# Expert rows gathered from two tables of 4 KB rows in place of one of 8 KB rows

## The edit

The table `uv` of 8 KB rows becomes two tables of 4 KB rows, and each item is gathered by two indirect DMAs, each with a semaphore of its own for each slot. The u gather waits for the dot product of the item six before, the v gather for its matmuls. The dot product waits for u alone, the matmuls also for v. To make room for six more semaphores, several that count single loads or stores are merged (`cb_in` with `n2_in`, `s_in` with `r_in`, `kv_out` with `y_out`), with the counts waited for adapted.

```diff
@@ gpsimd
+                picks = bass.IndirectOffsetOnAxis(ap=W["expert"][:, h % 3, g:g + 1], axis=0)
+                if e >= SLOTS:
+                    pool.wait_ge(S["e_dot"], e - SLOTS + 1)
+                pool.indirect_dma_start(out=W["uv"][:, e % SLOTS, 0:D], out_offset=None, in_=A["u"], in_offset=picks
+                                        ).then_inc(S["u_in"][e % SLOTS], 16)
                 if e >= SLOTS:
                     pool.wait_ge(S["e_y"], e - SLOTS + 1)
-                pool.indirect_dma_start(out=W["uv"][:, e % SLOTS, :], out_offset=None, in_=A["uv"],
-                                        in_offset=bass.IndirectOffsetOnAxis(ap=W["expert"][:, h % 3, g:g + 1], axis=0)
-                                        ).then_inc(S["e_in"][e % SLOTS], 16)
+                pool.indirect_dma_start(out=W["uv"][:, e % SLOTS, D:2 * D], out_offset=None, in_=A["v"], in_offset=picks
+                                        ).then_inc(S["v_in"][e % SLOTS], 16)
@@ vector
-                    dve.wait_ge(S["e_in"][e % SLOTS], 16 * (e // SLOTS + 1))
+                    dve.wait_ge(S["u_in"][e % SLOTS], 16 * (e // SLOTS + 1))
@@ tensor
+                pe.wait_ge(S["v_in"][e % SLOTS], 16 * (e // SLOTS + 1))
                 pe.wait_ge(S["e_gated"], e + 1)
@@ inputs
-        "uv": np.concatenate([x["peer_u"][0], x["peer_v"][0]], axis=1),
+        "u": x["peer_u"][0],
+        "v": x["peer_v"][0],
```

More of the change, by code:

```diff
@@ L887, in _ @@
         def _(sp):
-            sp.dma_start(S["before"][:, 1, :, :], A["state_in"]).then_inc(S["s_in"], 16)
-            sp.dma_start(A["kT_out"], S["kT"][:, :, 0:OWN]).then_inc(S["kv_out"], 16)
+            sp.dma_start(S["before"][:, 1, :, :], A["state_in"]).then_inc(S["state_keys_in"], 16)
+            sp.dma_start(A["kT_out"], S["kT"][:, :, 0:OWN]).then_inc(S["rows_out"], 16)
             def split(u):
@@ L900, in _ @@
                     wait_evacuated(sp, S, job_of("v", i, n))
-            sp.dma_start(A["v_out"], v[0:OWN, 0, 0:D]).then_inc(S["kv_out"], 16)
+            sp.dma_start(A["v_out"], v[0:OWN, 0, 0:D]).then_inc(S["rows_out"], 16)
         @block.scalar
@@ L943, in state @@
                 dve.wait_ge(S["g_ds"], h + 1)
-                dve.wait_ge(S["s_in"], 16)
+                dve.wait_ge(S["state_keys_in"], 16)
                 steps.did(nc.vector.tensor_copy(S["before"][:, 0, h, :], bank[:, 0, 0:GDV]))
@@ L1063, in _ @@
         def _(sp):
-            sp.dma_start(cb[:, :], A["const_b"]).then_inc(S["cb_in"], 16)
+            sp.dma_start(cb[:, :], A["const_b"]).then_inc(S["cb_n2_in"], 16)
             sp.dma_start(W["ck"][:, :, :], A["ckT"]).then_inc(S["cache_in"], 16)
@@ L1074, in oa_turn @@
                     sp.wait_ge(S["oa_turned"], 2)
-                    sp.dma_start(S["n2"][0:OWN, :], A["n2"]).then_inc(S["n2_in"], 16)
+                    sp.dma_start(S["n2"][0:OWN, :], A["n2"]).then_inc(S["cb_n2_in"], 16)
             walk({"split": split, "oa_turn": oa_turn})
@@ L1079, in _ @@
                 sp.wait_ge(S["s_out"][h], 16)
-            sp.wait_ge(S["kv_out"], 32)
+            sp.wait_ge(S["rows_out"], 32)
         @block.gpsimd
@@ L1196, in s_scores @@
                 steps.settle(dve)
-                dve.wait_ge(S["cb_in"], 16)
+                dve.wait_ge(S["cb_n2_in"], 16)
                 nc.vector.tensor_scalar(W["comb_s"][:, :], cb[:, B_COMB_S:B_COMB_S + DEC], W["s_z"][:, 1:2], S["coef"][:, 1:2],
@@ L1389, in _ @@
         def _(sp):
-            sp.dma_start(W["sk"][:, :], A["skT"]).then_inc(S["r_in"], 16)
-            sp.dma_start(W["iota"][:, :], A["iota"]).then_inc(S["r_in"], 16)
+            sp.dma_start(W["sk"][:, :], A["skT"]).then_inc(S["state_keys_in"], 16)
+            sp.dma_start(W["iota"][:, :], A["iota"]).then_inc(S["state_keys_in"], 16)
             for n in range(N_RAW_D):
@@ L1395, in _ @@
             sp.wait_ge(S["y_done"], 1)
-            sp.dma_start(A["y_out"], S["h"][rows, :]).then_inc(S["y_out"], 16)
-            sp.wait_ge(S["y_out"], 16)
+            sp.dma_start(A["y_out"], S["h"][rows, :]).then_inc(S["rows_out"], 16)
+            sp.wait_ge(S["rows_out"], 48)
         @block.gpsimd
@@ L1484, in _ @@
             nc.vector.tensor_reduce(S["n2_ss"][rows, 4:5], S["n2_ss"][rows, 0:4], AX.X, ALU.add).then_inc(S["n2_sum"], 1)
-            dve.wait_ge(S["n2_in"], 16)
+            dve.wait_ge(S["cb_n2_in"], 32)
             dve.wait_ge(S["n2_root"], 1)
@@ L1513, in first_8 @@
             def first_8(h):
-                dve.wait_ge(S["r_in"], 32)
+                dve.wait_ge(S["state_keys_in"], 48)
                 dve.wait_ge(S["r_s"], h + 1)
@@ L1633, in scores @@
             def scores(h):
-                pe.wait_ge(S["r_in"], 32)
+                pe.wait_ge(S["state_keys_in"], 48)
                 pe.wait_ge(S["r_q"], h + 1)
@@ L1677, in _ @@
             walk({"job": job, "turn": turn, "scores": scores, "lay_out": lay_out, "tables": tables, "item": item})
[L1680 to L1687, removed]
+SEMS = """ca_in xo_split ql_zero gq_rows_in gq_turned w_hi_done w_lo_done w_lo_pool job_done c_in q_zero d_init dve_step n_sq
+n_sum n_root n_x x_hi_done lam_sum lam_exp g_z g_zb g_la g_dd g_e g_kd g_lv g_le g_kl g_ql g_qb g_at g_merged g_kT
+g_kt g_kts k_gain k_sq k_sum k_root k_cos k_rsin k_turned k_spread k_scale k_done q_sq q_sum q_root q_done q_turned
+q_set s_after g_ds g_om g_o g_osq g_osum g_oroot cache_in xo_in s_sc s_max s_exp s_comb s_turned s_wT s_pv a_sc a_max
+a_nmax a_exp a_comb a_turned a_wT a_pv ob_done ob_turned ob_hi ob_split oa_done oa_turned oa_hi oa_split o_sq o_root
+m_sig m_mix mix_turned mix_hi mix_split n2_sq n2_sum n2_root n2_x x2_turned x2_place x2_hi x2_split x2_laid x2_kept
+r_turn r_q r_mm r_s r_index r_used t_sub t_exp t_spread t_turned t_expert t_gate e_zero e_dot e_gelu e_gated e_y
+y_done x_last_done cb_n2_in state_keys_in rows_out""".split()
+SEM_LISTS = {"x_split": 2, "w_in": N_RAW + N_RAW_D, "evac": 2, "x_in": KT, "u_in": SLOTS, "v_in": SLOTS, "s_out": GH}
 def build(nc, A):
```

## What the kernel has to compute

```python
q   = (xb @ w_q).reshape(T, 8, 2, 128)                  # xb = RMSNorm(h)
s   = einsum('thpd,hpnd->thpn', q, sub_keys)
idx, top_s = best 16 of the 16 x 16 sums of the two best 16, per token and head
g   = softmax(top_s)
act = gelu(einsum('thkd,td->thk', expert_u[idx], xb))
y   = h + einsum('thk,thkd->td', g * act, expert_v[idx])   # expert_u, expert_v: 16384 x 1024 f32
```

## Baseline

| what | value |
|---|---|
| median of the runs | 736.84 us |
| the profiled execution: its span on the slowest core (core 1) | 734.9 us |
| spans of the eight cores in it | 721.2 to 734.9 us |
| busy: PE, DVE, ACT, POOL | 613.8, 407.4, 286.4, 150.5 us |
| gathers (L1410): number, POOL time of one (median from 559 us on) | 72, 944 ns |
| gathers: median time from issue to landing | 12.7 us |
| first gather issued, first item's dot product | 493.9 us, 501.8 us |
| dot product L1607 (DVE), x72 | 1219 ns each |

### Its profile

The page is one execution under the profiler, slowest core; times in us unless marked ns, Lnnn a source line. Parts: engine busy times, 40 slices in busy tenths (PEclk is TensorE's granted clock), DMA queues, the critical chain, the costliest instruction groups (busy, mean ns, idle before and its releaser), DMA issues. The chain is left out here.

```text
span 734.9 us, 9426 instructions; the slowest of 8 cores (721.2 to 734.9 us)
## 1 busy us (share of the span) xinstructions
PE 613.8 (84%) x3592; PEld 459.7 (63%) x3592; DVE 407.4 (55%) x785; ACT 286.4 (39%) x535; POOL 150.5 (20%) x114
## 2 busy tenths in 40 slices
PE   5299949899889999999899998779788787758665
PEld 3288949899879998969768888655343332212211
DVE  0940794566551222215444577775697695685743
ACT  3443653535132211115445785564532431331311
POOL 2310072120200000000000024133335433423230
PEclk9577978999999999999999999876999999998999
DMA  8530113316004222213953457959999999999995
GB/s 252 201 114 2 59 57 115 121 52 229 1 4 158 84 92 84 87 58 113 302 209 115 146 199 248 289 224 274 335 335 334 330 329 340 330 333 327 329 340 197
DMA packets 22809, 142.33 MB, mean 194 GB/s; under 512 B 3580, under 2 KB 4636, under 8 KB 6252
## 3 DMA queue, kind: packets, MB, share of 16 engines
q0 software_dynamic: 10592, 76.05, 31.0%
q1 hardware_dynamic: 12172, 65.68, 26.6%
HBM read 139.79 MB, written 1.93 MB: 193 GB/s over the span
## 5 line engine op out<-in xcount | busy, mean ns | idle before, releaser
L212 DVE TENSOR_TENSOR w_lo<-all_w_all_raw,w_hi 128x1024 fp32r<-128x1024 f32 x94 | 121.8, 1339 | 123.7 <-ACT w_hi L201 123.5
L1674 PE MATMUL bank<-d_uv,d_act 128*72 128x512 f32 x288 | 146.1, 643 | 43.8 <-ACT d_act L1475 43.7
L1607 DVE SCALAR_TENSOR_TENSOR d_uv<-d_uv,d_xl 128x1024 f32<-128x1024 f32 x72 | 87.6, 1219 | 63.9 <-DMA d_uv<-in_uv,d_expert 63.5
L1674 PEld LDWEIGHTS bank<-d_uv,d_act 128*72 128x72 f32 x288 | 39.7, 152 | 131.8 <-ACT d_act L1475 76.8
L1410 POOL DMA_INDIRECT d_uv<-in_uv,d_expert x72 | 82.3, 1144 | 146.4 <-PE bank L1674 97.1
L201 ACT ACTIVATE w_hi<-all_w_all_raw 128x1024 fp32r<-128x1024 f32 x102 | 101.7, 1049 | 19.5 <-DMA all_w_all_raw<-in_w_all 16.4
L243 PE MATMUL bank<-gla_x_hi,w_hi 128*128 128x288 f32 x208 | 67.7, 326 | 27.9 <-DVE gla_x_lo L590 12.9
L243 PE MATMUL bank<-w_hi,gla_x_hi 128*128 128x256 f32 x256 | 73.4, 287 | 0.0
L244 PE MATMUL bank<-w_lo,gla_x_hi 128*128 128x256 f32 x256 | 72.8, 285 | 0.0
L245 PE MATMUL bank<-w_hi,gla_x_lo 128*128 128x256 f32 x256 | 72.8, 284 | 0.0
L1465 ACT ACTIVATE d_gelu<-d_dot 128x1 f32<-128x1 f32 x72 | 14.7, 204 | 143.8 <-DVE d_uv L1607 143.5
(11 more groups left out here) (297 smaller groups left out, 1096.0 us busy)
## 6 DMA issues: line engine op xcount, KB each, us to landing
all_w_all_raw<-in_w_all SPq DMA_DIRECT2D x51, 1024.0 KB, 6.2
mix_kT<-in_xT SPq DMA_DIRECT2D x8, 288.0 KB, 7.9
d_w_raw_d<-in_w_all SPq DMA_DIRECT2D x2, 1024.0 KB, 12.8
a_const_a<-in_const_a SPq DMA_DIRECT2D x1, 1469.0 KB, 18.3
d_uv<-in_uv,d_expert POOLq DMA_INDIRECT x72, 12.7
out_s_out<-all_scratch SPq DMA_DIRECT2D x4, 256.0 KB, 2.2
c_ck<-in_ckT SPq DMA_DIRECT2D x1, 1024.0 KB, 9.9
c_cv<-in_cv SPq DMA_DIRECT2D x1, 1024.0 KB, 12.6
```

The lines of the kernel that those rows point to most:

```text
L212: engine.tensor_tensor(S["w_lo"][slot][:, c], S["w_raw"][buf][:, c], S["w_hi"][slot][:, c].bitcast(F32), ALU.subtract).then_inc(S[RESTS_AT ...
L1607: nc.vector.scalar_tensor_tensor(out=W["uv"][:, e % SLOTS, 0:D], in0=W["uv"][:, e % SLOTS, 0:D], scalar=1.0, in1=W["xl"][:, g, :], op0=ALU ...
L1674: ins = nc.tensor.matmul(y_bank[rows, f, :], at, W["uv"][:, e % SLOTS, D + f * 512:D + (f + 1) * 512], start=e == 0, stop=e == items - 1)
```

## Timing with the edit

Run time went up by 1.9%.

The changed kernel takes 748.42 us (median of 4 runs, 746.23 to 753.36) against 739.67 us for the kernel before in the same set of runs: +8.75 us, a ratio of 1.0186 (95% interval 1.0131 to 1.0240). It is slower beyond the noise. The ratio lies inside the 2% on either side that counts as no change, but near its edge, and the interval reaches past it. (The 736.84 us known before were the median of the first three runs of the kernel before; a fourth, of 744.16 us, made it 739.67.)

A forecast was written before the change was run, and what follows sets the result against it. The prediction took the kernel to be bound by its DMA engines from 494 us on. Row packets +5, small packets +2.5 and the shorter end -2 summed to +5.5 us, giving 742 us, with a range of 725 to 761 us.

The forecast's parts named there:

- The three terms of the sum: Whole kernel: +5 us for added row packets, +2.5 us for small packets, -2 us at the end.
- The kernel is bound by its DMA engines from the first gather on: From 494 us to the end: DMA engines 99 to 100% busy at 330 to 334 GB/s.
- Splitting 9,216 rows adds 5 us of engine time: Gathers: 9,216 more packets of 4 KB, 576 x 9 ns = 5 us on each engine.
- a fixed part of 35 ns: Early loads: a line through 124 ns (about 2 KB) and 348 ns (7.3 KB) per packet gives about 35 ns fixed.
- taking a quarter of it: Added rows: only a quarter of the fixed 35 ns counted, as the first stretch also holds the start of loads.
- The small packets of 72 more gathers cost 2.5 us: Gathers: 72 more, each with 16 small packets, 72 x 35 ns = 2.5 us.
- About 2 us are saved at the end, since the last dot product no longer waits for v: After the last landing: 1.24 us of DVE and two small ACT steps drop out, about 2 us saved.
- The early refill of the u half is worth nothing: Gather queue: refilling u right after its dot product deepens the queue, worth nothing while engines are already full.
- GpSimd keeps up, at 1.9 us per item: Gather issue: twice as many gathers at 0.94 us each, 1.9 us per item against a period of 3.1 us.
- The DMA engines stay full: Stretch of the gathers: engines taken as already full, the same bytes moved, no term for idle time.

## Afterwards

### Why the prediction was right, and which of its steps were not

The forecast was 742 us, +5.5 us, in a range of 725 to 761 us and most likely within 2%. Measured: 748.42 us against 739.67, +8.75 us. The direction and the range held. The three terms of the sum had the right sign, but each was larger than what was measured, and the largest cost was missing: taken as measured, the terms give 3.6 + 0.65 - 1.2 = +3.0 us. That the sum came as near as 5.5 is in part luck.

- *The kernel is bound by its DMA engines from the first gather on.* Right: with seven eighths of each dot product left out the old kernel took the same time (ratio 1.0018, 0.9990 to 1.0047).
- *Splitting 9,216 rows adds 5 us of engine time.* Near: two packets of 4 KB took 6 ns longer than one of 8 KB, 6 x 576 rows per engine = 3.6 us. The line from which I had a fixed part of 35 ns ran through loads at the start of the kernel, which made it about six times too large; taking a quarter of it was a guess that came out well. It is not a fixed price: between the two kernels with the cut dot product, on another chip, the packets' time grew by 7.9 us.
- *The small packets of 72 more gathers cost 2.5 us.* Wrong size: they take 9 ns each, 72 x 9 = 0.65 us.
- *About 2 us are saved at the end, since the last dot product no longer waits for v.* Right in kind, 1.2 us in size. On the slowest core of the changed kernel the last u gather landed at 735.80 us and the last v gather at 737.04, so the dot product (735.82 to 737.06) ran while v still arrived. From the last packet to the end of the span it took 8.9 us before and 7.7 after, on the mean core. Only the dot product was hidden; the two ScalarE steps still came after the landing of v, as u was only 1.2 us ahead.
- *The early refill of the u half is worth nothing.* Borne out as far as one undisturbed execution goes: with the u gather waiting for the matmuls again the kernel was 9.4 us above the kernel before on its chip, and the stretch from the first to the last packet of the gathers was 238.5 us, against 238.1 in the changed kernel on another chip.
- *GpSimd keeps up, at 1.9 us per item.* This is the step that failed. The 0.94 us were the median; the mean of the kernel before was already 1.14 us, and 0.3 us pass to the next gather, neither of which the 1.9 us held. On the slowest core of the changed kernel the two gathers took 1.19 and 1.12 us on the mean, with the gaps 2.9 us of a period of 3.2 us. GpSimd's waits for free slots fell from 100 us to 6. What stretches the gathers are the dot products. On core 1 of the changed kernel (start us, us; timeline):

```profile
641.00 1.21 DVE L1611 SCALAR_TENSOR_TENSOR d_uv<-d_uv,d_xl 128x1024 f32<-128x1024 f32 x1
641.21 4.11 POOL L1411 DMA_INDIRECT d_uv<-in_u,d_expert  x1 [5.50 <-DVE d_expert L1596]
642.14 1.22 DVE L1611 SCALAR_TENSOR_TENSOR d_uv<-d_uv,d_xl 128x1024 f32<-128x1024 f32 x1
643.29 1.22 DVE L1611 SCALAR_TENSOR_TENSOR d_uv<-d_uv,d_xl 128x1024 f32<-128x1024 f32 x1
```

A gather that began beside the first of three dot products in a row was finished 0.8 us after the third. With the dot product cut to 128 columns the mean gather fell from 1.19 to 0.98 us (mean of the eight cores). The Trainium skill ("SBUF — State Buffer", Who interferes with whom) says that a VectorE instruction with two SBUF inputs contends with a GpSimd instruction that reads SBUF, and not with one that only writes it. The runs agree on both, as a gather reads its row numbers from SBUF and was held up, while 72 memsets in the same place, 40 of them beside a dot product, took 951 to 992 ns each.

- *The DMA engines stay full,* which the sum took for granted, so it had no term for idle engines. This is the missing term and the larger part of the loss: on the mean core the engines' idle time in the stretch rose from 3.1 to 8.5 us (+5.4), their own time from 225.5 to 229.5 us (+4.0).

The main cause of the +8.75 us is the time in which the DMA engines, which set the pace here, stood idle: +5.4 us on the mean core. Splitting each row in two added another 4.0 us of packet time, and 1.2 us came back at the end. Two things can make the engines idle, and each was seen without the other.

The first is the second gather itself. One tiny second gather of 16 rows of 32 bytes, with all rows left at 8 KB, cost as much as the whole change: ratio 1.0182 (1.0109 to 1.0255) beside 1.0186 (1.0131 to 1.0240), with 9.9 us of idle time. It takes GpSimd's slack, so each large gather goes out later: the bytes issued and not yet moved fell from 2.9 to 1.7 MB, as they did in the changed kernel (1.8). The idle time doesn't lie only where GpSimd had waited for the next head's table of row numbers: about a third of it falls between 2 us before and 6 us after the first gather behind such a wait. With a memset of 0.96 us in the tiny gather's place, which dot products don't hold up, GpSimd stayed at 2.3 us per item and nothing was lost (stretch 224.6 us, 3.5 us idle), and with the dot product cut the tiny gather cost only 1.0073 (1.0036 to 1.0111).

The second is the 4 KB rows. With the dot product cut, so that GpSimd has slack, two gathers of 4 KB rows still cost 1.0209 (1.0153 to 1.0266), and 1.0147 (1.0113 to 1.0181) when taken from one table, against 1.0073 for the tiny gather. There the first and the last DMA engine finish a gather 4.8 to 8.2 us apart, against 1.4 to 2.5 us with 8 KB rows (below: the drift). A slot is free only when the last engine has finished, and I take it that the first ones have then run out of work; the packet records don't name the engine, so this is argued and not shown.

How the 5.4 us divide between the two is not shown. In the changed kernel GpSimd hardly waited for slots, which speaks for the first; but giving GpSimd its slack back in that kernel brought no time back (ratio 1.0209 to the whole kernel before, with the drift at 6.0 to 8.2 us in place of 4.5 to 6.4).

What stays open: why the engines drift apart with 4 KB packets. Where the tables lie is at most a small part of it, as one table still gave 4.8 to 6.1 us. The completion records don't name the engine, so whether the same one is always last can't be seen. The Trainium skill ("DMA: Bandwidth & Descriptors", Latency and other measured facts) reports that engines 7 and 15 are usually slower in DMAs that GpSimd issues, with contention over the descriptor rings as its best guess, and no run here can show it. Also open is the 0.7% that a tiny second gather costs when GpSimd isn't held up. One gather per item with 4 KB packets, which would have parted packets and gathers fully, wasn't tried.

### What to carry to other kernels

When DMA engines are full, ask of a change not only what it adds to their time but what it takes from the lead of the engine that issues: count the issuing engine's time per item at its mean with the neighbours running, gaps included, and compare it with the period. Its waits for free buffers (100 us here) are the slack; where a second gather took nearly all of them, the DMA engines stood idle for 5.4 us more. Splitting one gather of long rows into two of half the length pays only if something waits for the first half alone; here that was the last dot product, worth 1.2 us against a loss of 9.4.

### What the runs showed of the hardware

- Packets of 8 KB and 4 KB are nearly even in bytes per engine time (390.6 ns against 2 x 198.3 ns on core 1); completion packets take 9 ns.
- GpSimd's time for an indirect gather hardly depends on its size: 0.84 us for 16 rows of 32 bytes, 0.94 us for 128 rows of 4 or 8 KB (medians).
- The 16 DMA engines finished a gather of 8 KB rows within 1.4 to 2.5 us of each other, and one of 4 KB rows 4.5 to 8.2 us apart, at the same bytes in all.
- An fp32 multiply with both inputs in SBUF on VectorE held up GpSimd's work on an indirect gather, three in a row for 4.11 us; it didn't hold up a memset (992 ns at most).
